# Moving transposes, score and mixing products, and the copies behind them, to other tiles in a retention layer

### What is the reference?

```python
def retention_mixer(h, wq, wk, wv, wg, gn, wo):   # 8 heads, q/k 256 wide, v 512 wide, chunks of 128
    q = rotary(heads(h @ wq)); k = rotary(heads(h @ wk)) * dk ** -0.5; v = heads(h @ wv)
    # with two chunks: scores under a decay mask, times v
    o = inner(q, k, decay) @ v
    o = o * lax.rsqrt(jnp.mean(jnp.square(o), axis=-1, keepdims=True) + RMS_EPS)   # per head
    o = o.reshape(B, S, H * dv) * gn
    gate = jax.nn.silu(h @ wg)
    return (gate * o) @ wo
```

### What was edited?

It moves calls to other tiles in the lists of TensorE, ScalarE and VectorE; none is added or taken out. On TensorE: in the value and gate pair of each head `ret_scores` goes from after tile 9 to after tile 8, and `ret_mix` from after tile 15 to after tile 14. In the first `wo` pair of each half the two transposes go from after tiles 7 and 8 to after B21 and B22 (tiles 3 and 5). In the query and key unit of head 0 they go from after tiles 2 and 3 to after tiles 3 and 4. On ScalarE and VectorE the squares, mean and inverse root of a head's output, the decay of the scores, and the copies of the transposed quarter go one to four tiles earlier in the lists.

```diff
 # TensorE
                     both_tokens(u, s, xT, s * PER_SLOT, 0, (s == 0, s == 0))
-                    if turns and s == (3 if hd else 2):
+                    if turns and s == 3:
                         own()
-                    if turns and s == (4 if hd else 3):
+                    if turns and s == 4:
                         pending()
...
-                    if t == SEVEN + 2:
+                    if t == SEVEN + 1:
                         ret_scores(hd)
-                    if t == SEVEN + REST + 2:
+                    if t == SEVEN + REST + 1:
                         ret_mix(hd)
...
             def wo_pair(half, n):
                 def between(t):
-                    if n == 0 and t == SEVEN or half == n == 1 and t == TAU2:
+                    if n == 0 and t == B21 or half == n == 1 and t == TAU2:
                         own()
-                    if n == 0 and t == SEVEN + 1 or half == n == 1 and t == TAU4:
+                    if n == 0 and t == B22 or half == n == 1 and t == TAU4:
                         pending()
...
 # ScalarE, pair after a head (the query and key unit: squares_of_o after tile 1 instead of 2)
                 hi(u, TAU1)
-                hi(u, TAU3)
                 if was_head:
                     squares_of_o(hd)
+                hi(u, TAU3)
...
                 hi(u, 9)
+                if was_head:
+                    batch_hi(0, aT_hi, QUADS - 1)
                 hi(u, 10)
...
                 hi(u, 11)
+                if was_head:
+                    batch_hi(1, aT_hi, QUADS - 1)
                 hi(u, 12)
...
-                hi(u, 13)
-                if was_head:
-                    batch_hi(0, aT_hi, QUADS - 1)
-                hi(u, 14)
-                if was_head:
-                    batch_hi(1, aT_hi, QUADS - 1)
-                for t in range(15, 18):
+                for t in range(13, 18):
                     hi(u, t)
...
 # VectorE, pair after a head (the query and key unit: mean and inverse one tile earlier)
                 lo(u, TAU3)
+                if was_head:
+                    mean_of_o(hd)
                 lo(u, B21)
                 if was_head:
-                    mean_of_o(hd)
+                    inverse_of_o(hd)
...
                 lo(u, TAU2)
                 tau4(u)
-                if was_head:
-                    inverse_of_o(hd)
...
                 lo(u, 9)
+                if was_head:
+                    batch_lo(0, aT_hi, aT_lo, QUADS - 1)
...
                 lo(u, 11)
+                if was_head:
+                    batch_lo(1, aT_hi, aT_lo, QUADS - 1)
...
                 lo(u, 13)
-                if was_head:
-                    batch_lo(0, aT_hi, aT_lo, QUADS - 1)
...
                 lo(u, 14)
-                if was_head:
-                    batch_lo(1, aT_hi, aT_lo, QUADS - 1)
...
 # VectorE, value and gate pair
-                for t in range(13, 16):
-                    lo(u, t)
+                lo(u, 13)
+                lo(u, 14)
                 decayed(hd)
-                for t in range(16, 19):
+                for t in range(15, 19):
                     lo(u, t)
```

More of the change, by code:

```diff
@@ L1465, in query_key_block @@
                     hi(u, 1)
+                    squares_of_o(hd - 1)
                     hi(u, 2)
-                    squares_of_o(hd - 1)
                     hi(u, 3)
@@ L2107, in query_key_block @@
                     lo(u, 2)
+                    mean_of_o(hd - 1)
                     lo(u, 3)
-                    mean_of_o(hd - 1)
+                    inverse_of_o(hd - 1)
                     lo(u, 4)
-                    inverse_of_o(hd - 1)
                     lo(u, 5)
```

### What does the profiler show before the change?

The page is one execution under the profiler, slowest core; times in us unless marked ns, Lnnn a source line. Parts: engine busy times, 40 slices in busy tenths (PEclk is TensorE's granted clock), DMA queues, the critical chain, the costliest instruction groups (busy, mean ns, idle before and its releaser), DMA issues.

```text
span 2544.6 us, 30524 instructions
## 1 busy us (share of the span) xinstructions
PE 2525.5 (99%) x11490; PEld 2085.0 (82%) x11490; DVE 1874.3 (74%) x2110; ACT 1425.0 (56%) x1745; POOL 32.1 (1%) x42
## 2 busy tenths in 40 slices
PE   9999999999999999999999999999999999999998
PEld 7888887888888888888888888887888888888887
DVE  6455555787877787887777877777887777778786
ACT  7444444555646556655556546555565565564564
POOL 0000000000000000000000000000000000000000
PEclk9999999999999999999999999999999999999999
DMA  8445456464555555455654655556555554546463
GB/s 306 153 154 175 138 194 214 150 232 165 213 184 204 193 207 190 169 185 182 205 197 165 224 191 180 182 180 212 185 214 200 199 198 180 217 159 237 149 238 126
DMA packets 133333, 486.58 MB, mean 191 GB/s; under 512 B 15056, under 2 KB 15312, under 8 KB 132304
## 3 DMA queue, kind: packets, MB, share of 16 engines
q1 hardware_dynamic: 131328, 476.65, 53.2%
q0 software_dynamic: 1728, 7.87, 0.9%
q10 hardware_dynamic: 144, 0.26, 0.0%
HBM read 482.63 MB, written 2.10 MB: 190 GB/s over the span
## 4 chain that ended last, share of the span: by engine, by line
PE 99%; DVE 0%; ACT 0%; issue 0%; DMA 0%; SPq 0%; DVEq 0%; ACTq 0%
PE acc L798 13%; PE acc L800 13%; PE acc L799 13%; PE sc L800 12%; PE sc L798 12%; PE sc L799 12%; PE acc L579 4%; PE acc L581 4%; PE acc L580 4%; PE tr L597 2%; PE mix L798 2%; PE mix L800 2%; PE mix L799 2%; PE sc L694 0%; PE tr L944 0%; PE mix L636 0%
## 5 line engine op out<-in xcount | busy, mean ns | idle before, releaser
L1806 DVE TENSOR_TENSOR w_lo<-raw,w_hi 128x1024 fp32r<-128x1024 f32 x694 | 849.0, 1232 | 364.1 <-ACT w_hi L1237 361.5
L1237 ACT ACTIVATE w_hi<-raw 128x1024 fp32r<-128x1024 f32 x694 | 732.6, 1059 | 636.4 <-PE sc L800 223.6
L798 PE MATMUL acc<-w_hi,xT_hi 128*128 128x512 f32 x826 | 323.8, 392 | 2.1 <-DVE h L1748 1.7
L800 PE MATMUL acc<-w_hi,xT_lo 128*128 128x512 f32 x826 | 321.9, 390 | 0.0
L799 PE MATMUL acc<-w_lo,xT_hi 128*128 128x512 f32 x826 | 321.6, 389 | 0.0
L1806 DVE TENSOR_TENSOR w_lo<-scratch,w_hi 128x1024 fp32r<-128x1024 f32 x203 | 247.0, 1222 | 95.5 <-ACT w_hi L1237 94.7
L1237 ACT ACTIVATE w_hi<-scratch 128x1024 fp32r<-128x1024 f32 x203 | 214.1, 1059 | 179.0 <-PE sc L800 69.7
L798 PE MATMUL sc<-w_hi,xT_hi 128*128 128x512 f32 x736 | 290.7, 395 | 0.0
L800 PE MATMUL sc<-w_hi,xT_lo 128*128 128x512 f32 x736 | 287.2, 390 | 0.0
L799 PE MATMUL sc<-w_lo,xT_hi 128*128 128x512 f32 x736 | 286.6, 389 | 0.0
L798 PE MATMUL acc<-w_hi,aT_hi 128*128 128x512 f32 x600 | 234.8, 391 | 3.5 <-issue 3.5
(11 more groups left out here) (252 smaller groups left out, 3871.8 us busy)
## 6 DMA issues: line engine op xcount, KB each, us to landing
raw<-in_w_stream SPq DMA_DIRECT2D x725, 512.0 KB, 4.5
scratch<-in_w_stream SPq DMA_DIRECT2D x170, 512.0 KB, 5.2
gain<-in_gains POOLq DMA_DIRECT2D x4, 1024.0 KB, 7.5
h<-in_x SPq DMA_DIRECT2D x2, 1024.0 KB, 8.9
scratch<-in_gn POOLq DMA_DIRECT2D x8, 256.0 KB, 4.4
scratch<-in_x_t SPq DMA_DIRECT2D x3, 512.0 KB, 8.8
scratch<-in_decay POOLq DMA_DIRECT2D x8, 192.0 KB, 3.1
out<-raw SPq DMA_DIRECT2D x1, 1024.0 KB, 3.9
```

What stands on the lines that cost most here:

```text
L798: pe.matmul(bank[:, :], x_hi, w_hi[:, c], start=start, stop=False, skip_group_check=True)
L800: return pe.matmul(bank[:, :], x_lo, w_hi[:, c], start=False, stop=stop, skip_group_check=True)
L1237: act.activation(w_hi[:, slot * SW:(slot + 1) * SW], mlp_raw(u, load_of(u, t)), ACT.Copy).then_inc(mlp_hi, 1)
L1806: dve.tensor_tensor(w_lo[:, c], mlp_raw(u, load_of(u, t)), w_hi[:, c].bitcast(F32), ALU.subtract).then_inc(mlp_lo, 1)
```

### How long did it take before?

| | us |
|---|---|
| median of 3 runs | 2546.75 (2546.45 to 2546.82) |
| the profiled execution's own time | 2546.82 |
| its span in the profile | 2544.6 |
| TensorE busy | 2525.5 (99%) |
| weight loads of TensorE busy | 2085.0 (82%) |
| VectorE busy | 1874.3 (74%) |
| ScalarE busy | 1425.0 (56%) |
| granted TensorE clock | 0.999 |

### What was predicted before the run?

The prediction took TensorE to bound the kernel (2525.5 of 2544.6 us busy). Scores 6.8, mix 5.8 and output-projection pairs 2.4 us summed to 15 us, cut to 13.5: 2560 us, range 2553 to 2567.

### What happened to the run time?

The edit cost 0.63% of the run time.

| | before | after |
|---|---|---|
| median, us | 2546.78 (2546.45 to 2547.43, 4 runs) | 2563.09 (2561.89 to 2564.43, 4 runs) |
| span of the profiled execution, us | 2544.6 | 2560.8 |
| TensorE busy, us | 2525.5 | 2531.9 |
| mean granted TensorE clock | 0.999 | 0.997 |

The ratio after to before is 1.0063, 95% interval 1.0046 to 1.0082: the change makes the kernel slower by 16.3 us. The span grew by 16.2 us; TensorE's busy time grew by 6.4 us of that although its work is the same, and its idle time by the other 9.8 us.

What follows compares the result with a forecast made beforehand.

Steps and rivals of the forecast that it cites:

- the heads' stops: Eight heads, TensorE waiting at score and mixing products moved ahead of their inputs: 6.8 us for scores plus 5.8 us for mix.
- the old waits: First output-projection pairs: waits for normalized output (about 1.05 us) and transposed quarter (1.75 us) go, 5.6 us in all.
- Scores and mix one tile earlier: Each head: scores 0.59 us late, mix 0.46 us late, each plus 0.26 us restart; 6.8 and 5.8 us over eight heads.
- the restart: After each wait in the heads, TensorE restarts some 0.26 us late; part may be drain that is hidden anyway.
- the new wait: First output-projection pairs: transposes after B21 precede the staged input made after VectorE's tile 7; about 4.0 us per pair.
- the forecast of +2.4 us net for the two pairs: First output-projection pairs: new wait of about 4.0 us each against removed waits, net +1.2 us each.
- The cut from 15 to 13.5 us: Whole kernel: the 15 us sum was lowered to 13.5 because part of the restart may be drain hidden anyway.
- The other side: Producers run ahead and staged output precedes B21's end, leaving only 5.6 us of removed waits: about 2541 us; faster 0.05.

### Why was the prediction right, and which of its terms were not?

The prediction said 2560 us in a range of 2553 to 2567, slower at 0.90. The kernel took 2563.09 us, 16.3 us more than before. Its sum by terms was 15 us, cut to 13.5; two terms were mis-sized (the heads' stops and the old waits), and one cost was missing (the lower clock behind the long waits).

**The main cause.** TensorE is the engine that bounds this kernel (99% busy), and the change puts 20 groups of its instructions (two of them in each of eight heads, two in each of two output-projection pairs) ahead in its list; in 18 of these TensorE now arrives before what the instructions read is made, and waits, since it works in program order. With the heads' products put back to their old tiles and the output-projection transposes too, so that only the copies and the transposes of head 0 stayed where the change put them, the kernel took 2540.16 us, 22.9 us less than the changed one and under the kernel before. The heads' products alone put back gave 2552.06 us, the transposes alone 2551.33 us: 11.0 and 11.8 us less.

**Scores and mix one tile earlier: right in kind, too large in size.** The prediction compared the start of the tile at which each product would now stand with the end of the copy that it needs, 0.59 us on average for the scores and 0.46 us for the mix, and added 0.26 us for each restart: 12.6 us for the 16 stops. With these products put back alone the kernel took 11.0 us less, 0.69 us for each stop; the trace shows 10.4 us lost there, counted from start to start of the matmuls. The lateness was about right, 0.54 and 0.46 us on average; it was the restart that was mis-sized: at all 16 stops the first matmul began 0.14 to 0.16 us after the copy's end, not 0.26, a figure that the prediction had read at one other wait. For the scores the average held better than the single heads, which owes something to luck: head 3 (counted from 0) was to be 0.25 us late and was 0.62, head 4 was to be 1.39 us late and was 0.75.

Why the inputs come when they do can be read from the lists. ScalarE's last copy for the scores stands behind the rounding of a weight tile, which waited 1.52 us for its DMA in head 3 and ended at 1362.60; the copy was done at 1363.09, and the scores began at 1363.23. The low half of the values stands behind VectorE's low half of the next unit's first tile; that ended at 1380.77, the values at 1381.42, the mix began at 1381.58.

**The output-projection transposes: the wait was foreseen, what follows it was not.** They now stand after the fourth half-size product (B21) instead of after the first ordinary tile (tile 7). The prediction saw that the staged half, which they read, is made only after VectorE's tile 7, and that the change leaves it there; it put the new wait at 4.0 us in each of two pairs, and the trace has 3.92 us in each. VectorE itself had stood for 2.82 us before its tile 7 (until 1401.85, in the first pair), waiting for ScalarE's rounding of that tile, which comes after the gate's activation and its table load in ScalarE's list; what an earlier place for the staged half would give was not tried.

The prediction took 5.6 us for the old waits that go. These went, and were worth 6.3 to 8.1 us: with TensorE's moves put back, all but that of head 0, the kernel took 6.6 us less than the kernel before (2546.78 less 2540.16 us), 6.3 us by the spans of the two profiles (2544.6 and 2538.3 us), and 8.1 us by the median of the kernel before on that chip (2548.28 us). With 0.16 us more than the recorded idle time at each of the four old waits, the 5.6 us become 6.2 us. So the forecast of +2.4 us net for the two pairs was the term furthest off: the transposes alone put back took 11.8 us off, and 11.8 less 6.6 is +5.2 us (+3.7 us with 8.1). The missing term is the clock: in the 3.9 us without work the granted clock fell from 1.00 to 0.50, and matmuls then started 0.43 us apart instead of 0.23, for some 5 us of work in the first pair and 3 us in the second; at half speed that is about 4 us of loss. With 32 transposes of a constant, whose results nobody uses, put into each of the two waits the clock stayed at 1.00 and the kernel took 2559.42 us, 3.7 us less (3.8 us on the timelines of the two pairs), although the staged half came no earlier. The Trainium skill, TensorE: Matmul & The Clock Gate, section "What's actually happening", says that a gate lowers TensorE's clock from 2.4 to 1.2 GHz when it has been idle; the trace agrees, with the granted clock at 0.50 behind both waits.

**The cut from 15 to 13.5 us went the wrong way.** The restart was indeed smaller than it had been put, but 16.3 us is what was measured: the heads' term was 1.6 us too large and the old waits were worth about 1 us more, and the clock's 3.7 us, for which the prediction had no term, outweighed both. That the forecast lies near the result owes something to these errors being of opposite sign.

**The other side.** The prediction's way to a faster kernel, 2541 us if none of the new waits arose, did not come about; it is about the time of the kernel with the heads' products and the output-projection transposes put back (2540.16 us). The move of the transposes in head 0 by one tile, of which the prediction has no term, shows no wait there that the kernel before had not: 0.4 us in both.

**Still open.** Scores and mix were put back together; their shares (5.5 and 4.9 us) are read from the trace, and the 0.6 us by which the 11.0 us exceed them were not located. Which of the moved copies ended which of the old waits was not tried one by one.

### What carries over to other kernels?

On this engine, which is busy nearly all the time, moving instructions ahead in its list gained nothing: 18 of the 20 groups brought a wait. So before such a move compare the time at which the engine will reach the instruction with the end of the last copy that feeds it, for each place where the instruction occurs, and move the producers first. Here the moved copies, with the transposes of head 0, took 6 to 8 us off, and TensorE's own moves put 22.9 us on. Behind a new wait of TensorE look at the granted clock of the next stretch too: here the work behind 7.8 us of waiting cost 3.7 us more.

### What did the runs show of the hardware?

- Behind each of two waits of 3.92 us TensorE's granted clock was 0.50 and its 128x512 matmuls started 0.43 us apart instead of 0.23; this cost 3.7 us over and above the 7.8 us of the waits. Transposes without use, put into the waits, kept the clock at 1.00.
- At 16 short waits (0.25 to 0.86 us idle) TensorE lost 0.16 us more than the recorded idle time, which is counted from the recorded end of the matmul ahead (0.39 us after its start), where the next would have started 0.23 us after it. Its first matmul began 0.14 to 0.16 us after the end of the copy that it waited for, and its granted clock over these stretches stayed at 1.00.
